# Weighted values of an attention unit issued in four pieces of two heads

## The diff under test

A unit's pv is split in four pieces of two heads each (2 matmuls); the waits stand at the first piece and the signal at the last. The pieces come from a queue in which a unit is due 5 steps after its qk, for all units. A step issues 4 pieces; 5 if the piece at the head is one or two steps late, 6 if it is two steps late and the first of its unit, 8 if it is more than two late. The first piece of a branch is held until 3 steps after the last piece of the branch before, or 1 step after it if that piece is itself 2 or more steps late. fin stands one step after the last piece was issued, and the sum of the outputs 4 steps after it.

```diff
--- before.py
+++ after.py
@@ -142,7 +142,7 @@
 
 
 LAG = 5
-FIRST_LAGS = (7, 7, 6, 6)
+FIN_STEPS = 3
 
 
 def chain_steps(g):
@@ -163,6 +163,7 @@
 
     due, ended, at = [], set(), [0]
     tails = []
+    queue, front = [], {"part": 0, "ended": -FIN_STEPS}
     bank6 = {"chain": False, "output": False, "free": 0}
 
     def later(n, step):
@@ -180,6 +181,27 @@
                 bank6["output"], bank6["free"] = False, at[0] + 2
             yield d[1]
 
+    def weighted():
+
+        late = at[0] - queue[0][0] if queue else 0
+        allowed = 8 if late > 2 else 6 if late == 2 and front["part"] == 0 else 5 if late else 4
+        for _ in range(allowed):
+            if not queue or queue[0][0] > at[0]:
+                return
+            if queue[0][4] == 0 and at[0] < front["ended"] + (1 if at[0] - queue[0][0] >= 2 else FIN_STEPS):
+                return
+            _, g, ph, j, ti, last = queue[0]
+            yield ("pv", g, ph, j, ti, front["part"])
+            front["part"] += 1
+            if front["part"] == 4:
+                front["part"] = 0
+                queue.pop(0)
+                if last:
+                    front["ended"] = at[0]
+                    later(1, ("fin", g, ph))
+                    if ph != "fox":
+                        later(4, ("sum", g, ph))
+
     def outputs():
         if tails and tails[0][0] <= at[0] and not bank6["chain"] and not bank6["output"] and bank6["free"] <= at[0]:
             _, g = tails.pop(0)
@@ -188,11 +210,12 @@
             later(2, ("o_out", g))
 
     def rest():
-        while due or tails:
+        while due or tails or queue:
             at[0] += 1
             yield from ready(("fin",))
             yield from ready(("pm", "vp"))
-            yield from ready(("pv", "sum", "o_out"))
+            yield from weighted()
+            yield from ready(("sum", "o_out"))
             yield from outputs()
 
     def writes6(step):
@@ -231,16 +254,12 @@
                 later(2, ("vp", g, j))
             elif ph == "win" or j >= 2 * g:
                 later(3, ("pm", g, ph, j))
-            lag = FIRST_LAGS[ti] if ti < len(FIRST_LAGS) else LAG
-            later(lag, ("pv", g, ph, j, ti))
-            if ti == len(tiles) - 1:
-                later(lag + 1, ("fin", g, ph))
-                if ph != "fox":
-                    later(lag + 4, ("sum", g, ph))
+            queue.append((at[0] + LAG, g, ph, j, ti, ti == len(tiles) - 1))
             yield from ready(("fin",))
             yield from ready(("pm", "vp"))
             yield from advance(chain)
-            yield from ready(("pv", "sum", "o_out"))
+            yield from weighted()
+            yield from ready(("sum", "o_out"))
             yield from outputs()
 
     def chain_of(g, n_units):
@@ -1211,21 +1230,23 @@
                 i_.then_inc(*e_qk.up(u))
             elif kind == "pv":
                 u = s[1:4]
-                _, ph, j, ti = s[1:5]
+                _, ph, j, ti, part = s[1:6]
                 Pt = Pts[place[u] % 9]
-                if ph == "win" or ph == "slc" and j >= 2 * g:
-                    e.wait_ge(*e_pm.at(u))
-                else:
-                    e.wait_ge(*e_ex.at(u))
-                if ph == "fox":
-                    e.wait_ge(*vp_done(g, j))
-                for h in range(8):
-                    if ti == 0 and h == 0 and (g, ph) != (SEQ[0], "fox"):
+                if part == 0:
+                    if ph == "win" or ph == "slc" and j >= 2 * g:
+                        e.wait_ge(*e_pm.at(u))
+                    else:
+                        e.wait_ge(*e_ex.at(u))
+                    if ph == "fox":
+                        e.wait_ge(*vp_done(g, j))
+                    if ti == 0 and (g, ph) != (SEQ[0], "fox"):
                         e.wait_ge(*e_fin.at(branch_before(g, ph)))
+                for h in (2 * part, 2 * part + 1):
                     V = VPs[j % 8][:, h, 0:65] if ph == "fox" else (VW if ph == "win" else VS)[:, j, h // 4, :]
                     c = (FOX_COL if ph == "fox" else NSA_COL)[h]
                     i_ = mm(e, bank(4 + h // 4)[:, (h % 4) * 65:(h % 4) * 65 + 65], Pt[:, c:c + 128], V, ti == 0 and h % 4 == 0, False)
-                i_.then_inc(*e_pv.up(u))
+                if part == 3:
+                    i_.then_inc(*e_pv.up(u))
             elif kind == "c_qk":
                 _, _, grp, pr = s
                 r0 = grp * 64
```

## What the kernel has to compute

```python
# per query block of 128 rows; 8 heads of 64
def fox_attention(q, k, v, f_logit, b_f):            # all keys up to the query
    c = cumsum(log_sigmoid(f_logit + b_f))
    s = q @ k.T * SCALE + c[q] - c[k]
    return masked_softmax(s, k <= q) @ v

def nsa_attention(...):                              # 8 heads in 2 key/value groups
    p_cmp = masked_softmax(q @ kc.T * SCALE + bias)  # compressed keys; also ranks blocks of 64 keys
    o_cmp = p_cmp @ vc
    o_slc = masked_softmax(q @ k_sel.T * SCALE + bias) @ v_sel   # the 16 best blocks
    o_win = masked_softmax(q @ k_win.T * SCALE + bias) @ v_win   # the last 512 keys
    return gates[0] * o_cmp + gates[1] * o_slc + gates[2] * o_win

merged = sigmoid(g_a) * (o_fox @ w_br_fox) + sigmoid(g_b) * (o_nsa @ w_br_nsa)
x = x + merged @ w_out
x = x + square(relu(rms_norm(x) @ w_ff1)) @ w_ff2
return rms_norm(x)
```

## Where the time went without the edit

| | before |
|---|---|
| median of 3 runs | 1739.22 us (1736.6, 1739.22, 1847.48) |
| profiled execution: its own time | 1729.59 us |
| profiled execution: span of the slowest core | 1728.0 us (cores 1717.3 to 1728.0) |
| granted TensorE clock, mean of a core | 0.959 to 0.964 |
| TensorE busy | 1556.8 us (90%), 14440 matmuls |
| ScalarE busy | 932.6 us (54%) |
| VectorE busy | 737.0 us (43%) |
| GpSimd busy | 203.5 us (12%) |
| 432 to 864 us (attention): TensorE, ScalarE, VectorE busy | 361.4, 388.4, 264.1 us of 432 |
| 400 to 1080 us: ScalarE's exp waited for TensorE | 73.3 us in 87 waits, the longest 5.1 |
| 400 to 1080 us: TensorE waited for exp | 64.8 us in 218 waits, the longest 1.1 |
| 400 to 1080 us: TensorE's score and value matmuls waited for fin's product of win or slc | 10.7 us in 8 waits, the longest 4.1 |

### Profiler output for the unedited kernel

The page is one execution under the profiler, slowest core; times in us unless marked ns, Lnnn a source line. Parts: engine busy times, 40 slices in busy tenths (PEclk is TensorE's granted clock), DMA queues, the critical chain, the costliest instruction groups (busy, mean ns, idle before and its releaser), DMA issues.

```text
span 1728.0 us, 39948 instructions; the slowest of 8 cores (1717.3 to 1728.0 us)
## 1 busy us (share of the span) xinstructions
PE 1556.8 (90%) x14440; PEld 883.4 (51%) x14440; DVE 737.0 (43%) x1616; ACT 932.6 (54%) x1278; POOL 203.5 (12%) x259
## 2 busy tenths in 40 slices
PE   5899999778888888787878789999999999999997
PEld 2556656655555555555555554444444444444443
DVE  2234333266666675656455542332340440540522
ACT  3455543188988989898979793332230330330311
POOL 4000113001111110101010101222100000000000
PEclk9999999778999999899989899999999999999999
DMA  9543336632333232324142468110356365364443
GB/s 177 128 110 113 112 109 106 97 64 46 58 53 64 41 64 39 64 39 71 33 64 39 70 164 245 49 49 25 102 176 208 113 192 186 115 190 159 147 147 121
DMA packets 156418, 179.32 MB, mean 104 GB/s; under 512 B 62273, under 2 KB 124538, under 8 KB 154052
## 3 DMA queue, kind: packets, MB, share of 16 engines
q1 hardware_dynamic: 132244, 129.53, 25.6%
q0 software_dynamic: 23984, 47.22, 17.4%
HBM read 192.05 MB, written 48.53 MB: 139 GB/s over the span
## 4 chain that ended last, share of the span: by engine, by line
PE 67%; ACT 14%; issue 7%; DVE 5%; DMA 4%; SPq 2%; DVEq 0%; POOL 0%; ACTq 0%; POOLq 0%
PE pair L1011 65%; ACT arena L931 11%; DMA arena<-w1v 2%; DMA arena<-xf 1%; DVE arena L1527 1%; DMA arena<-h_own 1%; PE pair L1020 1%; DVE arena L1579 1%; ACT arena L1007 1%; ACT arena L1001 1%; ACT arena L942 1%; PE pair L1257 1%; DVE arena L1597 0%; SPq L666 0%; PE pair L1284 0%
## 5 line engine op out<-in xcount | busy, mean ns | idle before, releaser
L1011 PE MATMUL pair<-arena 128*128 128x512 bf16 (+10 forms) x13724 | 1520.1, 272 | 124.2 <-ACT arena L931 70.1
L1011 PEld LDWEIGHTS pair<-arena 128*128 128x128 bf16 (+2 forms) x13724 | 838.5, 100 | 775.7 <-issue 237.9
L931 ACT ACTIVATE arena<-pair 128x1024 bf16<-128x1024 f32 x620 | 596.8, 1033 | 84.2 <-PE pair L1011 81.0
L963 ACT ACTIVATE arena<-pair 128x512 f32<-128x512 f32 x128 | 76.0, 597 | 314.7 <-PE pair L1011 313.0
L1723 DVE SCALAR_TENSOR_TENSOR arena<-pair,arena 128x512 bf16<-128x512 f32 x128 | 88.0, 690 | 116.6 <-ACT arena L963 116.6
L1527 DVE TENSOR_TENSOR arena<-arena 128x528 bf16<-128x528 bf16 x272 | 114.1, 457 | 2.6 <-ACT arena L923 1.9
L1686 DVE TENSOR_TENSOR arena<-pair,arena 128x512 f32<-128x512 f32 x32 | 20.5, 685 | 199.4 <-PE pair L1011 199.4
L829 POOL DMA_DIRECT2D wf_bf<-wf x64 | 31.7, 495 | 343.2 <-ACT arena L931 336.8
L1706 DVE TENSOR_TENSOR arena<-pair,arena 128x512 f32<-128x512 f32 x32 | 22.1, 692 | 109.8 <-PE pair L1011 109.7
L951 ACT ACTIVATE arena<-pair 128x512 f32<-128x512 f32 x32 | 19.1, 597 | 91.9 <-PE pair L1011 91.9
L849 POOL TENSOR_TENSOR arena<-arena 128x512 bf16<-128x512 f32 x32 | 40.5, 1264 | 137.4 <-DVE arena L1709 137.4
(11 more groups left out here) (144 smaller groups left out, 767.0 us busy)
## 6 DMA issues: line engine op xcount, KB each, us to landing
arena<-wf_bf SPq DMA_DIRECT2D x256, 128.0 KB, 3.3
arena<-wf_bf SPq DMA_DIRECT2D x128, 256.0 KB, 4.1
arena<-xf SPq DMA_DIRECT2D x32, 512.0 KB, 4.3
wf_bf<-wf POOLq DMA_DIRECT2D x64, 256.0 KB, 4.7
arena<-xo SPq DMA_DIRECT2D x16, 512.0 KB, 4.7
out<-arena SPq DMA_DIRECT2D x15, 512.0 KB, 5.4
h_own<-arena POOLq DMA_DIRECT2D x8, 512.0 KB, 5.1
q_own<-arena POOLq DMA_DIRECT2D x8, 512.0 KB, 3.0
```

Of the source, the lines that this page charges most:

```text
L931: e.activation(Pts[n % 9], scores(u)[:, :], AF.Exp, scale=SCALE).then_inc(*e_ex.up(u))
L963: e.activation(sqr[n % 2], up_bank(stl, ffc)[:, 0:512], AF.Square).then_inc(*g_sq.up(n))
L1011: return e.matmul(o, lhsT, rhs, start=first, stop=last, skip_group_check=True)
```

## Measured

The edit hardly moved the run time (+0.29%).

| | before | after |
|---|---|---|
| median | 1733.53 us (22 runs) | 1738.51 us (22 runs) |
| ratio after / before | | 1.0029, 95% interval 1.0018 to 1.0040 |
| profiled execution: span, slowest core | 1728.0 us | 1736.6 us |
| granted TensorE clock of the cores | 0.959 to 0.964 | 0.950 to 0.962 |
| attention: first to last exponential, median of 8 cores | 694.2 us | 699.8 us |

The kernel became slower by 0.29%, some 5 us. Medians include runs in which one die's granted clock was lower; the ratios leave them out. The length of attention is worked out from the trace: the start of the last of the 620 exponentials less the start of the first, on each core. It grew by 5.6 us, about the whole of the loss.

A forecast was written before the change was run, and what follows sets the result against it. ScalarE's exponentials were taken to bound attention. From about 1738 us, 6 us of 13 us exposed waits at branch starts would go and 1 us be added for fin, giving 1733 us, range 1722 to 1742.

The forecast's parts named there:

- ScalarE sets the pace: Attention: 620 exponentials of 1033 ns fill most of the stage; they wait only 81.0 us for TensorE, the most reordering can bring.
- matmul counts don't change: Whole kernel: no matmul is removed, so everything outside the order of the pv stays as it is.
- the danger: Win branch's end: its last pv slips one step, leaving one step for fin before the next branch's first pv.
- I add 1 us: Win branch's end: cost of the later fin, on top of the 10.7 us that matmuls wait for its product today.
- 13 us of exposed waits at the double steps: Starts of all 48 attention branches: ScalarE's waits put down to TensorE bursts; about half, 6 us, would go.
- the two score pairs: Branch start: they absorb about one step of the 0.5 us that two double steps put TensorE behind.
- the five waits of 1.04, 1.36, 0.95, 1.50 and 1.84 us: Short fox branches, 7 to 13 steps in: waits put down to the bursts, 6.7 us over half the stage.
- the longer fox branches: Attention: long fox branches, like the slc ones, were said to show next to nothing of the burst waits.
- The strongest way to the other side: Attention: catch-up over seven steps, not two, meets more chain steps; fin's waits double to some 20 us, 1748 us.

## Looking back

### Why the prediction was wrong

The prediction said 1733 us, a gain of about 5 us. The kernel got slower by 0.29% (0.18 to 0.40), about 5 us.

**The main cause.** Spreading the late pieces over more steps moved the last value matmuls of every full win branch (five units, fourteen of the sixteen) from the fourth to the fifth step of the slc branch behind it, and with them fin, VectorE's read-out of the accumulator, from the fifth to the sixth. In ten of the sixteen that put fin behind c_sum, the summing of the compressed scores, in VectorE's queue (1.44 us of work where one such place was read), while the first pv of slc stayed in the seventh step and had to wait. The changed kernel with only this undone took 1.0001 of the time before (0.9991 to 1.0010); the old kernel with only this done, and no pieces, took 1.0032 (1.0020 to 1.0044). Attention grew by 5.6 us. At the boundary itself the traces show 2.3 us of it, lost by the tenth step and summed over nine long slc branches. The rest goes and comes with the position of fin too (attention -0.2 us with fin put back, +5.2 us with the last value matmuls, fin and the sum alone moved). Much of it goes together with TensorE's clock: the lower of its two levels lasted 111 us of attention before, 124 in the changed kernel, 113 with fin put back, and 130 with fin alone moved (on four cores, which had 111 before). From the spread between cores 13 us more of it are worth about 3.3 us, an estimate. Each of these lengths is from one trace, and why that level lasts longer when fin is late is not shown.

**Right: ScalarE sets the pace and matmul counts don't change.** The 620 exponentials took 1034 ns each against 1033, and their wait for TensorE grew from 81.0 to 85.4 us (slowest core of each trace).

**Right: the danger was seen.** The prediction said that the last pv of a win branch slips by one step and leaves one step for fin.

**Wrong: its price, "I add 1 us".** The waits for fin's product rose from 10.7 to 16.6 us, and from 8 to 16, and the two runs, with fin put back and with fin alone moved, put the whole cost of the later fin at 5 us. The 1 us came from no row. It treated fin as a piece of work with one step of room; what counts is what is ahead of it in VectorE's queue. In a run of the changed kernel with c_sum held behind fin the one step was enough: the wait for fin fell to 9.2 us. The time stayed at 1.0032 (1.0020 to 1.0044); in five branches the chain's transposes then waited for the delayed c_sum, which makes 1.8 us, and the rest of that loss is open.

**Wrong: the term that carried the gain, 13 us of exposed waits at the double steps, half of it to be had.** The double steps are those in which the kernel before issues the value matmuls of two units, steps 8 and 9 of a branch. With fin put back and the pieces kept in fox and slc the gain was nothing: ratio 1.0001, attention 0.2 us shorter, where 6 us were expected. With 609 of the double steps' value matmuls left out altogether, some 32 us of TensorE, attention became 3.7 us shorter and the kernel 0.15% faster. By the prediction's own working the two score pairs take up most of TensorE's debt of about 0.5 us at a branch's start; it then put waits down to the bursts by their place, and read the place wrongly. It called the five waits of 1.04, 1.36, 0.95, 1.50 and 1.84 us waits 7 to 13 steps into short fox branches. They stand in the fox branches of the blocks 9, 10 and 12, which have 20, 22 and 26 units, in the steps 8, 9 and 12, then 15, and 18. The last two are far behind the double steps, and the longer fox branches, said to show next to nothing, have such waits too (block 15, steps 8 and 10: 1.24 and 1.36 us).

What TensorE did there is in its timeline before. Two of the places:

```profile
484.25 1.14 PE L1011 MATMUL pair<-arena 128*128 128x65 bf16 x16 [0.92 <-DVE arena L1571]
...
739.21 0.61 PE L1257 MATMUL pair<-arena 128*128 128x128 bf16 x8 [1.50 <-DVE arena L1660]
```

The first stands ahead of ScalarE's wait of 1.04 us at 485.55: the first pv of a fox branch waited for fin. The second stands ahead of its wait of 1.84 us at 740.84: the transposes of the chain waited for a copy out of the shared PSUM bank. Just ahead of both, TensorE itself was idle and waiting for VectorE. At the first place its clock was at the lower level as well, from 482.1 to 488.9 us, where ScalarE's waits of 1.04 and 1.36 us stand; in the 6.8 us before, at the higher level, it had been busy for 5.24. The stretch, its length, the busy us of TensorE, its weight loads, VectorE, ScalarE and GpSimd, the granted clock (0.50 is 1.2 GHz), the DMA share and GB/s:

```profile
482.10:488.90 6.80, 5.36 (x82) 4.38 (x80) 6.09 (x18) 4.39 (x5) 1.26 (x1) 0.50 0.00 1
```

Of the 80 us that the exponentials waited for TensorE before (from the first exponential on, median of 8 cores), 49 stand in such stretches or within 1 us behind them, though these are 16% of the stage. So what the prediction took for a burst of matmuls was at these places a wait for another engine, and at the first one slow matmuls behind it. Spreading the matmuls removed neither: with fin put back and the pieces kept, TensorE waited 8 times for fin, as before, and the lower level lasted 113 us. In the changed kernel the first of these waits is still there, and longer:

```profile
488.40 1.12 PE L1030 MATMUL pair<-arena 128*128 128x65 bf16 x20 [1.14 <-DVE arena L1592]
```

**The range and the stated other side.** The range of 1722 to 1742 us holds the median of 1738.51 us, but by luck in part: it was laid around a start of about 1738 us, and the kernel before measured 1733.53 over 22 runs. The sign was wrong. The strongest way to the other side was named with the right part (fin's waits) but joined to a longer catch-up that meets the chain; the catch-up proved harmless, since the kernel that kept it in fox and slc and had fin in its old place lost nothing. The waits for fin rose to 16.6 us, not to 20.

### What to carry to other kernels

Where an engine that sets the pace waits for a second one, look up what that second engine waited for, and at which clock it worked, before you call it overloaded: where it stood idle for a third engine, spreading its own work changes nothing. Count the steps of a wait before you put it down to a step. When a schedule is stretched, list for every step that others wait for which instructions now stand ahead of it in its own queue; one changed order on VectorE cost here as much as the whole change was to bring. A run that leaves the suspected work out tells roughly what there is to gain before anything is rebuilt; its clock has to be read beside it.

### What the runs showed of the hardware

A cast on VectorE of 128x380 numbers from f32 to bf16 took 0.35 us when it ran alone and 1.26 us when an addition on GpSimd ran beside it. In the six traces, on all cores, this cast stands 96 times: the 32 that overlap the addition took 1.25 to 1.27 us, and each ended 0.21 to 0.23 us after the addition had; the 64 others took 0.35 us. The addition is the one that fin releases, so which of VectorE's instructions is slowed depends on the order of fin and c_sum. GpSimd's timeline before, then of the kernel with c_sum held behind fin:

```profile
510.84 1.26 POOL L833 TENSOR_TENSOR arena<-arena 128x512 f32<-128x512 f32 x1 [3.94 <-DVE arena L1571]
```

```profile
513.29 1.26 POOL L854 TENSOR_TENSOR arena<-arena 128x512 f32<-128x512 f32 x1 [4.61 <-DVE arena L1594]
```

In both kernels the slow cast overlaps it (511.06 to 512.32 and 513.51 to 514.77). In the changed kernel the same cast ran from 513.37 to 513.72, before the addition that started at 515.85, and it was short. The Trainium skill (GPSIMD Engine Reference, "1. Specifications") says that GpSimd's interfaces to SBUF are shared with VectorE and that they contend when VectorE runs in a mode of two ports or reads two inputs from SBUF; the overlap agrees with it, but no row shows whether the cast ran in such a mode, and the port as the reason was not tried by itself.
